# Group norm of a recurrence with one token per row: sums by two-column products, factors spread by products with the unit matrix

### What is the reference?

```python
y = rwkv7_scan(r_h, w_h, k_h, v_h, -kk, kk * a_h)
mu = jnp.mean(y, axis=-1, keepdims=True)
var = jnp.mean(jnp.square(y - mu), axis=-1, keepdims=True)
yn = ((y - mu) * lax.rsqrt(var + GN_EPS)).reshape(B, S, RWKV_WIDTH) * lnx_g + lnx_b
out = yn + bonus.reshape(B, S, RWKV_WIDTH)
...
br_a = (y_a * jax.nn.silu(z_a)) @ w_pa[l]
br_b = (y_b * jax.nn.silu(z_b)) @ w_pb[l]
merged = jax.nn.sigmoid(g_a) * br_a + jax.nn.sigmoid(g_b) * br_b
x = x + gate[:, None, :] * (merged @ w_o[l])
```

### What was edited?

The sums of squares are no longer formed with 512 columns and the result in every row. Each 128x128 block of squares becomes the stationary operand and two columns of `head_ones` (one per head) the moving one, so the result has one token per partition and two columns; 32 such products fill 64 columns of bank 0. One variance instruction, one root and one reciprocal act on these 128x64 values. Then 64 products spread the factors to the rows: a column of the 64, repeated 64 times, is the stationary operand, the unit matrix the moving one, and the result is 64 rows by 128 tokens. The scaling reads these factors from PSUM. VectorE does the eight scalings in a row, and only then the takes and rests; a pair product waits for the scaling that frees its bank.

```diff
+    gn_stat, gn_spread = m.gcols[:, 0, 0:8 * N], S("gn_spread")
+    heads_of = m.const("head_ones")[:, 0:P:RL]
...
-            pe.wait_ge(var, N)
+            pe.wait_ge(normed, j + 1)
...
-                nc.tensor.matmul(m.ps[:, n, :], m.const("head_ones"), gsq[n], start=True, stop=True).then_inc(summed, 1)
+                for t in range(4):
+                    last = nc.tensor.matmul(m.ps[:, 0, 8 * n + 2 * t:8 * n + 2 * t + 2], gsq[n][:, t * P:(t + 1) * P], heads_of,
+                                            start=True, stop=True)
+                last.then_inc(summed, 1)
+            pe.wait_ge(inverse, 1)
+            for n in range(N):
+                for t in range(4):
+                    for hh in range(2):
+                        col = 8 * n + 2 * t + hh
+                        last = nc.tensor.matmul(m.ps[64 * hh:64 * hh + 64, n, t * P:(t + 1) * P],
+                                                gn_stat[:, col:col + 1].to_broadcast([P, RL]), m.const("ident"),
+                                                start=True, stop=True)
+                last.then_inc(gn_spread, 1)
...
-            for n in range(N):
-                act.wait_ge(var, n + 1)
-                nc.scalar.activation(rt[n], rt[n], ACT.Sqrt).then_inc(rooted, 1)
+            act.wait_ge(var, 1)
+            nc.scalar.activation(gn_stat, gn_stat, ACT.Sqrt).then_inc(rooted, 1)
...
+            dve.wait_ge(summed, N)
+            nc.vector.tensor_scalar(gn_stat, m.ps[:, 0, 0:8 * N], 1.0 / RL, GN_EPS, ALU.mult, ALU.add).then_inc(var, 1)
+            dve.wait_ge(rooted, 1)
+            nc.vector.reciprocal(gn_stat, gn_stat).then_inc(inverse, 1)
+            for n, (p, hf) in enumerate(unit):
+                dve.wait_ge(gn_spread, n + 1)
+                nc.vector.scalar_tensor_tensor(rwkv(p, hf), rwkv(p, hf), m.par("lnx_g", p), m.ps[:, n, :], ALU.mult, ALU.mult
+                                               ).then_inc(normed, 1)
             for n in range(N):
-                dve.wait_ge(summed, n + 1)
-                nc.vector.tensor_scalar(rt[n], m.ps[:, n, :], 1.0 / RL, GN_EPS, ALU.mult, ALU.add).then_inc(var, 1)
-            dve.wait_ge(squared, N)
-            for n, (p, hf) in enumerate(unit):
-                dve.wait_ge(rooted, n + 1)
-                nc.vector.reciprocal(rt[n], rt[n]).then_inc(inverse, 1)
-                dve.wait_ge(inverse, n + 1)
-                nc.vector.scalar_tensor_tensor(rwkv(p, hf), rwkv(p, hf), m.par("lnx_g", p), rt[n], ALU.mult, ALU.mult
-                                               ).then_inc(normed, 1)
-                if n >= 2:
-                    take_attention(2 * n - 4)
-                    take_attention(2 * n - 3)
-                    rest_of_rwkv(n - 2)
...
+                take_attention(2 * n)
+                take_attention(2 * n + 1)
+                rest_of_rwkv(n)
```

More of the change, by code:

```diff
@@ L2711, in finish_outputs @@
     gsq = [m.chunk(F_GA + n // 2, half(n % 2)) for n in range(N)]
-    rt = [m.tmp[:, n, :] for n in range(N)]
+    gn_stat, gn_spread = m.gcols[:, 0, 0:8 * N], S("gn_spread")
+    heads_of = m.const("head_ones")[:, 0:P:RL]
     osq = [m.tmp[:, q, :] for q in range(2)]
```

### Where does the old version spend its time?

The page is one execution under the profiler, slowest core; times in us unless marked ns, Lnnn a source line. Parts: engine busy times, 40 slices in busy tenths (PEclk is TensorE's granted clock), DMA queues, the critical chain, the costliest instruction groups (busy, mean ns, idle before and its releaser), DMA issues. The chain is left out here.

```text
span 2648.3 us, 40847 instructions
## 1 busy us (share of the span) xinstructions
PE 2496.5 (94%) x17329; PEld 2026.8 (77%) x17329; DVE 1412.4 (53%) x2031; ACT 853.8 (32%) x1401; POOL 950.4 (36%) x505
## 2 busy tenths in 40 slices
PE   7998999999999999999989979999998998888997
PEld 5887778888888888887767547778786777887786
DVE  6112553253242221223478499999994665666844
ACT  3214553321121110123443355444424542123231
POOL 3212424443243332343544216345432102121674
PEclk9999999999999999999999999999998999999999
DMA  3113313122222111112224303233233002102423
GB/s 133 49 42 102 106 32 104 51 75 88 88 88 84 60 40 48 48 48 88 64 73 145 110 15 105 86 119 129 64 124 131 17 17 90 36 4 76 174 72 111
DMA packets 82086, 207.68 MB, mean 78 GB/s; under 512 B 8393, under 2 KB 21745, under 8 KB 81905
## 3 DMA queue, kind: packets, MB, share of 16 engines
q1 hardware_dynamic: 74992, 192.48, 22.6%
q10 hardware_dynamic: 6912, 12.59, 1.3%
HBM read 170.81 MB, written 35.27 MB: 78 GB/s over the span
## 5 line engine op out<-in xcount | busy, mean ns | idle before, releaser
L332 PE MATMUL ps<-region_rounded,weights_hi_by_slot 128*128 128x512 f32 x2432 | 962.9, 396 | 38.1 <-DVE region_rounded L610 14.0
L333 PE MATMUL ps<-region_rounded,weights_hi_by_slot 128*128 128x512 f32 x2432 | 952.3, 392 | 0.0
L334 PE MATMUL ps<-region_rounded,weights_lo_in_place 128*128 128x512 f32 x2432 | 952.0, 391 | 0.0
L326 POOL TENSOR_TENSOR weights_lo_in_place<-wbuf,weights_hi_by_slot 128x1024 fp32r<-128x1024 f32 x194 | 485.9, 2508 | 715.1 <-ACT weights_hi_by_slot L322 715.0
L332 PEld LDWEIGHTS ps<-region_rounded,weights_hi_by_slot 128*128 128x128 f32 x2432 | 460.7, 189 | 146.8 <-issue 42.5
L333 PEld LDWEIGHTS ps<-region_rounded,weights_hi_by_slot 128*128 128x128 f32 x2432 | 460.5, 189 | 98.3 <-issue 4.0
L334 PEld LDWEIGHTS ps<-region_rounded,weights_lo_in_place 128*128 128x128 f32 x2432 | 460.0, 189 | 97.0
L322 ACT CAST weights_hi_by_slot<-wbuf 128x1024 fp32r<-128x1024 f32 x194 | 201.7, 1043 | 352.0 <-DMA wbuf<-w_mlp 220.6
L2048 DVE MAX8 gcols<-region 128x8 f32<-128x384 f32 (+5 forms) x192 | 171.6, 894 | 6.1
L2050 DVE MATCH_REPLACE8 region<-gcols,region 128x384 f32<-128x384 f32 (+5 forms) x192 | 168.2, 876 | 0.0
L1353 POOL TENSOR_TENSOR region_rounded<-region,region_rounded 128x512 fp32r<-128x512 f32 x64 | 83.0, 1297 | 215.1 <-DVE region_rounded L1494 215.1
(11 more groups left out here) (331 smaller groups left out, 3383.6 us busy)
## 6 DMA issues: line engine op xcount, KB each, us to landing
wbuf<-w_mlp SPq DMA_DIRECT2D x64, 512.0 KB, 3.6
wbuf<-w_hn SPq DMA_DIRECT2D x37, 512.0 KB, 4.1
wbuf<-w_in SPq DMA_DIRECT2D x25, 512.0 KB, 3.7
region<-xT SPq DMA_DIRECT2D x24, 512.0 KB, 6.6
xtra<-w_ada SPq DMA_DIRECT2D x32, 384.0 KB, 4.3
scratch_hn_out<-tmp ACTq DMA_DIRECT2D x48, 256.0 KB, 2.8
region<-scratch_hn_out SPq DMA_DIRECT2D x24, 512.0 KB, 8.3
wbuf<-w_att SPq DMA_DIRECT2D x20, 512.0 KB, 3.7
```

The source lines that it names most:

```text
L326: self.nc.gpsimd.tensor_tensor(self.m.lo4[:, n % SLOTS, :], self.m.raw4[:, n % SLOTS, :], self.m.hi4[:, n % SLOTS, :].bitcast(F32), ALU.su ...
L332: nc.tensor.matmul(out, m.hi4[:, s, w], m.rounded(hi + k, half(hf)), start=(k == 0), stop=False)
L333: nc.tensor.matmul(out, m.hi4[:, s, w], m.rounded(lo + k, half(hf)), start=False, stop=False)
L334: return nc.tensor.matmul(out, m.lo4[:, s, w], m.rounded(hi + k, half(hf)), start=False, stop=(k == KT - 1))
```

### What were the times without the change?

| what | us |
|---|---|
| median of three runs | 2646.71 |
| the profiled execution's own time | 2650.12 |
| its span in the trace | 2648.3 |
| TensorE busy | 2496.5 (94%) |
| VectorE busy | 1412.4 (53%) |
| ScalarE busy | 853.8 (32%) |
| GpSimd busy | 950.4 (36%) |
| first mean product of the last stage starts at | 2435.46 |
| last variance product ends at | 2449.45 |
| first pair product starts at | 2450.31 |

### What was predicted before the run?

The prediction took TensorE to bound the stage: pair products starting 9 us later, less 5 us of waits removed, lose about 4 us, giving 2651 us, between 2646 and 2660 us.

### What happened to the run time?

The edit hardly moved the run time (+0.25%).

The changed kernel takes 2654.62 us, median of six runs (2648.45 to 2656.68), against 2646.49 us for six runs of the kernel before: ratio 1.0025, 95% interval [1.0015, 1.0035]. By the ratio that is 6.6 us more, 4.0 to 9.3 by its interval; the two medians alone lie 8.1 us apart, inside that interval. The profiled execution took 2653.41 us, its span is 2651.6 us. VectorE is busy for 1379.4 us instead of 1412.4, TensorE for 2503.0 us instead of 2496.5.

What follows compares the result with a forecast made beforehand.

Steps and rivals of the forecast that it cites:

- The direction: Whole kernel: a loss of about 4 us, to 2651 us.
- the worth of the relief: Pair products: eight VectorE reciprocals of 3.34 us vanish, which buys at most 5 us of TensorE waits and slow passes.
- The outcome that I held for likelier: Whole kernel: time within 0.2% of the kernel before, chance 0.52.
- some 87: Pair products: 384 TensorE passes of about 0.23 us fill some 87 us of a 92 us stretch.
- The sums, which I put at 5 to 6 us: Sums of squares after the means: 64 weight loads with two columns each, 5 to 6 us in place of 7.03.
- the sentence on the slower outcome: Spread runs in series and gaps bring slower passes: pair products start near 2467 us, 2658 us in all.
- Variance, root, reciprocal and first spread product: Between sums and spread: these wait for one another with TensorE idle, about 2 us.
- The spread, which I put at 9 us: Before the pair products: 64 float32 products in two 128-column passes, 14 us in series, 9 us with some overlap.
- The pair products were to start 9 us later: Start of the pair products: near 2459.5 us, 9 us later than in the kernel before.
- the loss of about 4 us: Net effect: pair products start 9 us later but run without 5 us of waits, a loss of about 4 us.
- GpSimd's gating ends in time: Pair products: GpSimd's gating still ends some 6 us before it is needed, so it adds no wait.

### Why was the prediction right, and what was mis-sized?

The main cause of the measured outcome (2654.62 us, ratio 1.0025 [1.0015, 1.0035]) lies on TensorE, which bounds the stage from the first mean product to the first output product. That stage took 120.6 us instead of 112.1, 8.5 us more. The change gives TensorE 9.3 us of new work at the front of the stage, the spread of the factors to the rows, and makes the sums of squares 4.0 us longer (10.9 us instead of 6.9); the chain of variance, root and reciprocal is 0.3 us longer, and VectorE's relief gives back 5.1 us.

The largest part of the 8.5 us is TensorE's clock. In the block of two-column sums the granted clock fell from 2.4 to 1.2 GHz and came back only in the middle of the spread. With 128 columns in place of two in the sums the clock stayed at 2.4 GHz and the stage took 114.8 us, 5.8 us less; the kernel then took 1.0012 [1.0003, 1.0021] times the time of the one before. The 2.7 us that are left are the spread at the full clock (7.2 us) and 0.3 us each in sums and chain, less the 5.1 us. The 128 columns cost something themselves: the sums took 7.2 us with them, and two-column sums at the full clock would take 6.3 us (eight of them, put between the mean products, took 0.79 us). So by an estimate the fall of the clock cost 10.9 - 6.3 = 4.6 us in the sums and 9.3 - 7.2 = 2.1 us in the spread, 6.7 us in all, and without it the change would have lost about 1.8 us. Why the clock falls in these sums, no run shows.

The stage's times are of one trace each, and two of the changed kernel, 120.6 and 120.7 us. The whole times have intervals of some 2.5 us to either side: 8.5 us lies inside that of the change (4.0 to 9.3 us), and the 5.8 us rest on the traces, since the intervals of the two kernels overlap.

- I forecast 2651 us, 4.3 us more, in the range 2646 to 2660 us, with a chance of 0.52 for a change within 0.2% and 0.44 for slower by more. The direction, the engine that bounds the stage and the worth of the relief were right. The outcome that I held for likelier did not come: the ratio is 0.25% over 1, and its interval begins below 0.2%.
- That taking the reciprocals off VectorE buys at most 5 us was right, and is shown alone. With the kernel before and its reciprocals cut to 64 of 512 columns, 22.4 us of VectorE's work went and the stage lost 5.0 us. In the changed kernel TensorE has no wait left between the first and the last pair product, and these 384 passes take 87.3 us, where I had some 87.
- The sums, which I put at 5 to 6 us in place of 7.03, are the term that was mis-sized. They took 10.9 us on the chain of work that ended last. At the full clock they come to the 6.3 us above, a little over my bound, so the count of weight loads was nearly right; what failed was that I priced the passes at the clock of the kernel before. From 2440 us on they ran at 1.2 GHz. I had slow passes only in the sentence on the slower outcome, and there as a result of gaps, not of the sums themselves.
- Variance, root, reciprocal and first spread product, which I put at about 2 us, took 1.2 us. ScalarE's table load of 1.28 us was over before the sums were.
- The spread, which I put at 9 us, between 14 in series and full overlap, took 9.3 us, but by two errors that cancel: luck. At the full clock it takes 7.2 us, 0.056 us a pass, half of the 0.11 us that I had for a pass in series, so the two column halves overlap fully; the first part of it, at 1.2 GHz, adds the 2.1 us.
- The pair products were to start 9 us later. Measured from the first mean product, they start 13.6 us later: 4.0 us by the sums that I had as a gain of 1 to 2 us, 9.3 us by the spread, 0.3 us by the chain. So the loss of about 4 us became 8.5 us in the stage. The forecast lies between the 8.5 us that came and the 1.8 us that its own terms give at the full clock; that its range held the result owes something to luck.
- That GpSimd's gating ends in time, some 6 us before it is needed, was right in the main: TensorE's pair products wait for nothing in the changed kernel. VectorE's split behind the last gating ended at 2503.61 us, some 3 us before the pass that reads it, by an estimate from the count of passes.

### What carries over to other kernels?

What an engine off the critical path saves is worth at most the idle time of the bounding engine in that stage, with the slow passes behind it: here 5 of 22 us. Before an elementwise step is made small by products on the bounding engine, price those products at the front of the chain, where nothing hides them. And read the granted clock of the new stretch: here it fell within a block of two-column products that had no gap, stayed low into the spread behind them, and the same products with 128 columns made the stage 5.8 us shorter.

### What did the runs show of the hardware?

- TensorE's granted clock fell to 0.50 in a stretch in which the engine was recorded busy without a gap, with two-column passes behind 128x128 weight loads (means of 0.63, 0.65 and 0.66 over that stretch in three traces); it was 1.00 throughout with 128 columns behind the same loads, and 1.00 with the two-column passes in groups of eight between 512-column ones. The Trainium skill's page "TensorE: Matmul & The Clock Gate", section "HAM oscillation — how this bites in real kernels", tells of such falls in waits between groups of products. The rows agree: the passes behind a wait of 3.1 us in the kernel before ran at 0.56, and with the sums between the mean products the clock fell in an idle time of 1.97 us, behind 24 two-column passes. The fall within the block of sums came with no wait.
- A shorter wait left the clock as it was: in 1.19 us of idle time behind 128-column sums it stayed at 1.00.
- A two-column pass with its 128x128 float32 load took 0.099 us at the full clock (0.79 us for eight), a 128-column one 0.112 us (7.16 us for 64): at this size 126 more columns cost 13 ns.
- VectorE's reciprocal took 3.34 us on 128x512 float32 values and 0.54 us on 128x64.
